# Merging the first RMSNorm stage into the conv-branch stage of an encoder block on eight cores

## The chip, the cores and the metric

The kernel runs on all eight NeuronCores of one Trainium2 chip. Each core takes one of the eight batch rows and does the same work on it; nothing is exchanged between cores. The metric is the device time of one launch in microseconds, which is that of the slowest core. A core has a matrix engine (TensorE, PE in the rows, with weight loads shown as PEld), a vector engine (VectorE, DVE), an engine for activation functions (ScalarE, ACT), a general engine (GpSimd, POOL) and a queue that here only starts transfers (SyncE, SP). The engines run side by side, each its own instructions in the order in which they were written, and wait for each other through semaphores. TensorE writes into PSUM, eight banks of 512 floats for each of the 128 partitions.

## What is computed

One layer of a hybrid encoder, on a sequence of 4096 rows of 1024 channels. What the change touches is the first line and the Conformer branch:

```python
u = rms_norm(h, norm_mix_g[l])            # per row: x * rsqrt(mean(x*x) + 1e-6) * g
proj = u @ w_in[l]
conv_a, conv_gate, q, k, v, gate_logits = jnp.split(proj, split_idx, axis=-1)

z = conv_a * jax.nn.sigmoid(conv_gate)
z = depthwise_conv(z, conv_dw_w[l], conv_dw_b[l])      # 31 taps, centred
z = jax.nn.silu(layer_norm(z, conv_ln_g[l], conv_ln_b[l]))
conv_out = z @ w_conv_out[l]
```

After it come windowed attention, the merge of the branches, a second RMSNorm and a conv feed-forward layer, and a last RMSNorm. They are the same in both kernels.

## The kernel before

The program is a row of stages, each with buffers of its own. At the end of a stage `drain_dmas` and `emit` let all engines meet before the next begins. Within a stage a small scheduler (`Sched`) notes for each buffer who wrote and read it last, and gives each operation the waits that follow. It does not reorder: an engine does its operations in the order in which the Python code issues them, so the order of the calls is the order in each queue. Nearly every operation is recorded in a helper, which is why the profile puts it on the helper's line: L193 is `ACT`, L196 `TT` (two tensors), L203 `TS` on POOL and L200 on DVE (tensor and scalar), L207 `STT` (multiply and add), L217 `MEMSET`, L224 `MM` (matmuls), L232 `TRS` (transposes), L239 `DMA`.

**First stage, the norm.** The 32 tiles i of 128 rows are loaded into four buffers `xt` by SP. `rms_stats` (L282) squares a tile on ACT (the square itself goes to `junk`, its sum to `ssq`), takes the root on ACT, the reciprocal on DVE, and scales the tile into one of two bf16 buffers `xs` on POOL. `rms_tr` (L298) transposes the scaled tile on TensorE into a PSUM bank, bank 0 or 1 in turns. `rms_back` (L305) multiplies that bank by the gain and copies it to `uT` on DVE, the transposed and normed input [128, 8, 4096] in bf16 that all later stages read. Tile i is squared in one pass of the loop, transposed in the next, copied in the one after.

**Second stage, the conv branch.** First `z` (two buffers) is cleared on DVE. The 1024 channels go in eight blocks c of 128. For a block, POOL starts the transfers of the weights `wa` and `wg`, and `build_dg` writes 31 diagonal matrices of the taps on DVE (block 0's at the start, those of the next block in step 3). Then ten steps follow (L380). In step tt below 8, TensorE multiplies A(tt) (eight matmuls with `wa`) and G(tt) (eight with `wg`) for 512 columns, ACT takes the sigmoid of G into `sg`, and DVE multiplies A and `sg` into `z`. In the same step TensorE does the conv of column tile ct = tt-2: 25 taps (`NPE_TAPS`), each one matmul with a diagonal. The other six taps are `STT` operations on DVE, which add to the same bank, and ACT adds the bias and writes `yb`. At the end of a block SP stores `yb`.

Later, the second norm uses the same three functions with `pool_pow=True`: the root is then two small operations on POOL (`t_std` and a power, `t_rstd`), and the scaling is on DVE. The trace has these forms there.

Of the kernel before, what the change touches and what calls it, by code (L numbers as in the profile page):

```python
# [13 lines left out]
S_LEN = 4096  # L14
# [123 lines left out]
def build(debug=False, nphase=99):  # L138
# [37 lines left out]
    with top:  # L176
# [105 lines left out]
        def rms_stats(src, srcB, i, tmp, pool_pow=False, pool_scale=False):  # L282
            junk, junkB, ssq, ssqB, std, stdB, rstd, rstdB, xs, xsB, TBs = tmp
            j = i % 2
            ACT(junk[:], src[:], AF.Square, [srcB], [junkB, ssqB[j]], accum=ssq[j][:])
            if pool_pow:
                TS(std[j][:], ssq[j][:], 1.0 / D, ALU.mult, [ssqB[j]], [stdB[j]], s2=1e-6, op1=ALU.add, eng="pool")
                TT(rstd[j][:], std[j][:], neghalf[:], ALU.pow, [stdB[j], constB], [rstdB[j]], eng="pool")
            else:
                ACT(std[j][:], ssq[j][:], AF.Sqrt, [ssqB[j], constB], [stdB[j]], bias=eps6[:], scale=1.0 / D)  # L290
                RECIP(rstd[j][:], std[j][:], [stdB[j]], [rstdB[j]])
            if pool_scale:
                TS(xs[j][:], src[:], rstd[j][:], ALU.mult, [srcB, rstdB[j]], [xsB[j]], s2=1.0, op1=ALU.mult,
                   eng="pool")
            else:
                TS(xs[j][:], src[:], rstd[j][:], ALU.mult, [srcB, rstdB[j]], [xsB[j]])
# [14 lines left out]

        def rms_tmp(st, TBs):
            junk = sb(st, "junk", [128, D], BF16)
            ssq = [sb(st, "ssq%d" % i, [128, 1], F32) for i in range(2)]
# [3 lines left out]
            return (junk, Buf(), ssq, [Buf(), Buf()], std, [Buf(), Buf()], rstd, [Buf(), Buf()], xs, [Buf(), Buf()], TBs)  # L318

        with ExitStack() as st:  # L320
            xt = [sb(st, "xt%d" % i, [128, D], F32) for i in range(4)]
            xtB = [Buf() for _ in range(4)]
            tmp = rms_tmp(st, (0, 1))
            for i in range(34):
                if i < 32:
                    DMA("sp", [(xt[i % 4][:], x_d[i * 128:(i + 1) * 128, :])], xtB[i % 4], (), [xtB[i % 4]])
                    rms_stats(xt[i % 4], xtB[i % 4], i, tmp, pool_scale=True)
                if 1 <= i <= 32:
                    rms_tr(i - 1, tmp)
                if i >= 2:  # L330
                    rms_back(i - 2, V_G1, tmp)
            if debug:
                DMA("sp", [(dap(u_dbg, 0, [[S_LEN, 128], [128 * S_LEN, 8], [1, S_LEN]]), uT[:])], uTB[0], uTB, [])
            S.drain_dmas()
            S.emit()
        if nphase <= 0:
            return nc

# [8 lines left out]
        with ExitStack() as st:  # L347
# [14 lines left out]
            A_, G_, Y_ = (0, 1), (2, 3), (4, 5, 6)  # L362
            NPE_TAPS = 25
            def build_dg(cc):
# [4 lines left out]
            for c in range(8):  # L369
                b = c % 2  # L370
                DMA("pool", [(wa[b][:], w_a_d[c])], waB[b], (), [waB[b]])
                DMA("pool", [(wg[b][:], w_g_d[c])], wgB_[b], (), [wgB_[b]])
# [7 lines left out]
                for step in range(10):  # L380
                    tt = step
                    if step == 3 and c + 1 < 8:
                        build_dg(c + 1)
# [10 lines left out]
                    if 0 <= ct < 8:  # L394
# [5 lines left out]
                        for k in range(NPE_TAPS, 31):  # L400
# [3 lines left out]
                            [PB[yk], vecsB], [ybB[b]], bias=vcol(V_CB + c), multi=True)  # L404
                DMA("sp", [(y_scr.ap()[c * 128:(c + 1) * 128, :], yb[b][:])], ybB[b], [ybB[b]], [yscrB[c]])
            S.drain_dmas()
            S.emit()
# [680 lines left out]
```

How the kernel before makes its waits and increments, by code:

```python
                def body(e, items=items):  # L120
                    for waits, fn, key in items:
                        for k, v in waits:
                            e.wait_ge(semobjs[k], v)
                        if fn is None:
                            continue
                        if key[0] == "e":
                            fn(e).then_inc(semobjs[key], 1)
                        else:
                            fn(e, semobjs[key])
# [107 lines left out]
            def fn(e, sem):  # L237
                for o, i in pairs:
                    e.dma_start(out=o, in_=i).then_inc(sem, 16)
```

## Time and profile before

| | us |
|---|---|
| median of 2 runs | 3371.27 (3369.07 to 3373.48) |
| the profiled execution, its own time | 3370.08 |
| its span, first to last instruction, slowest core | 3368.5 |
| spans of the eight cores | 3351.3 to 3368.5 |
| TensorE busy | 3071.1 (91% of the span) |
| VectorE busy | 1708.0 (51%) |
| ScalarE busy | 1001.4 (30%) |
| GpSimd busy | 397.8 (12%) |

The profile shows one execution on the slowest core. Its 40 slices are 84 us each; TensorE is busy for three tenths of the first and nine tenths or more of the next six, which belong to the conv branch. A busy TensorE is not one at its peak, since matmuls overlap and their ends are modelled; the distance between the starts of two groups of matmuls is the better measure of their pace. In a timeline a row is a group of like instructions: start, duration, engine, line, operation, what is written from what, shapes, count, and in brackets how long the engine had been idle and what it waited for.

### The profile page before, as it was taken

Reading aid. Unit: us, or ns where it says so; the run is one execution under the profiler, and the core shown is the slowest. Engines: PE = TensorE matmul, PEld = TensorE weight load, DVE = VectorE, ACT = ScalarE, POOL = GpSimd, SP = SyncE. Lnnn points to the kernel's source line nnn. Section 1 sums busy time; section 2 is a strip of 40 time slices with the busy share of each in tenths; the row PEclk is TensorE's granted clock in tenths of the full one; section 3 lists DMA queues with packets and bytes.
Section 4 is the critical chain, followed back from the end, with each engine's and each line's share of the span. In section 5 each row is a group of like instructions: output and inputs, shape, how many; then the busy total and the mean of one; then the engine's idle time right before and its main releaser. Section 6 shows DMA issues by size and latency. Waiting matters only on the chain. (4 is left out here: it accounts for less than half of the span.)

```text
span 3368.5 us, 43929 instructions; the slowest of 8 cores (3351.3 to 3368.5 us)
## 1 busy us (share of the span) xinstructions
PE 3071.1 (91%) x14888; PEld 1388.2 (41%) x14888; DVE 1708.0 (51%) x2498; ACT 1001.4 (30%) x1682; POOL 397.8 (12%) x301
## 2 busy tenths in 40 slices
PE   3999999899999798998989399979999999998999
PEld 2444444334444343443433144434444444443444
DVE  5666666522222146647466334456666666663222
ACT  5111111123333234637364422222222222221111
POOL 4000000064342200000000033310000000000000
PEclk9999999999999887778786599989999999999999
DMA  6313010012121321211210354535211211225553
GB/s 206 60 39 57 20 25 14 34 68 79 54 81 39 61 28 26 40 27 35 32 32 14 77 161 150 154 97 107 57 39 39 56 38 41 54 63 166 181 181 134
DMA packets 203001, 241.31 MB, mean 72 GB/s; under 512 B 108448, under 2 KB 159776, under 8 KB 197408
## 3 DMA queue, kind: packets, MB, share of 16 engines
q1 hardware_dynamic: 187088, 198.13, 19.3%
q0 software_dynamic: 15696, 40.38, 7.8%
q8 instruction: 125, 2.05, 0.3%
q14 instruction: 92, 0.75, 0.1%
HBM read 188.47 MB, written 90.37 MB: 83 GB/s over the span
## 5 line engine op out<-in xcount | busy, mean ns | idle before, releaser
L224 PE MATMUL ps<-t_z,t_dg 128*128 128x512 bf16 x1600 | 353.8, 379 | 0.0
L207 DVE SCALAR_TENSOR_TENSOR ps<-t_z,t_vecs,ps 128x512 f32<-128x512 bf16 x384 | 289.7, 755 | 122.1 <-PE ps L224 86.9
L224 PE MATMUL ps<-t_uT,t_wua 128*128 128x512 bf16 x1408 | 334.3, 380 | 6.1 <-DMA t_wua<-w_ua 6.1
L224 PE MATMUL ps<-t_uT,t_wuv 128*128 128x512 bf16 x1408 | 334.6, 381 | 3.6 <-DVE t_uv L211 3.6
L224 PE MATMUL ps<-t_wd,t_actt 128*128 128x512 bf16 x1408 | 306.5, 381 | 10.3 <-PEq L112 8.9
L663 PE MATMUL ps<-t_pT,t_vb 128*128 128x128 bf16 (+2 forms) x1280 | 222.8, 300 | 77.2 <-DVE t_pT L196 62.9
L193 ACT ACTIVATE t_pT<-ps 128x512 bf16<-128x512 f32 (+1 forms) x404 | 223.7, 573 | 135.5 <-PE ps L224 103.8
L193 ACT ACTIVATE t_sa<-ps,t_vecs 128x512 f32<-128x512 f32 x176 | 121.0, 687 | 428.1 <-DVE ps L207 428.1
L211 DVE CAST t_uv<-ps 128x512 bf16<-128x512 f32 x176 | 122.2, 695 | 229.3 <-PE ps L224 229.3
L224 PEld LDWEIGHTS ps<-t_z,t_dg 128*128 128x128 bf16 x1600 | 155.4, 97 | 190.6
L224 PEld LDWEIGHTS ps<-t_wd,t_actt 128*128 128x128 bf16 x1408 | 138.2, 98 | 178.6 <-issue 14.3
L224 PEld LDWEIGHTS ps<-t_uT,t_wua 128*128 128x128 bf16 x1408 | 137.9, 98 | 173.4 <-issue 8.0
L224 PEld LDWEIGHTS ps<-t_uT,t_wuv 128*128 128x128 bf16 x1408 | 138.1, 98 | 171.5 <-issue 6.7
L224 PE MATMUL ps<-t_uT,t_wq 128*128 128x512 bf16 x768 | 197.1, 403 | 12.0 <-DMA t_wq<-w_q 12.0
L224 PE MATMUL ps<-t_wv,t_uT 128*128 128x512 bf16 x768 | 175.3, 390 | 17.1 <-ACT t_vt L193 17.1
L224 PE MATMUL ps<-t_uT,t_wk 128*128 128x512 bf16 x768 | 184.3, 383 | 0.0
L193 ACT ACTIVATE t_yb<-ps,t_vecs 128x512 bf16<-128x512 f32 x64 | 44.0, 687 | 462.4 <-DVE ps L207 462.4
L211 DVE CAST t_kT<-ps 128x512 bf16<-128x512 f32 x96 | 66.4, 692 | 213.1 <-PE ps L224 213.1
L663 PEld LDWEIGHTS ps<-t_pT,t_vb 128*128 128x128 bf16 (+1 forms) x1280 | 102.1, 117 | 168.9 <-issue 157.2
L196 DVE TENSOR_TENSOR t_pT<-t_pT,t_E 128x512 bf16<-128x512 bf16 (+1 forms) x340 | 134.2, 405 | 49.4 <-ACT t_pT L193 45.9
L207 DVE SCALAR_TENSOR_TENSOR t_ab<-ps,t_vecs,t_sa 128x512 bf16<-128x512 f32 x176 | 132.2, 751 | 52.9 <-ACT t_sa L193 52.9
L224 PE MATMUL ps<-t_uT,t_wgBt 128*128 128x512 bf16 x512 | 123.1, 384 | 31.9 <-DMA t_wgBt<-w_gB 31.9
(114 smaller groups left out, 3903.4 us busy)
## 6 DMA issues: line engine op xcount, KB each, us to landing
t_xt<-x SPq DMA_DIRECT2D x64, 512.0 KB, 4.9
act_scr<-t_ab SPq DMA_DIRECT2D x22, 1024.0 KB, 3.9
t_actt<-act_scr SPq DMA_DIRECT2D x14, 1408.0 KB, 11.2
h_scr<-t_hT SPq DMA_DIRECT2D x32, 512.0 KB, 5.3
t_ht<-h_scr SPq DMA_DIRECT2D x32, 512.0 KB, 3.9
out<-t_ot SPq DMA_DIRECT2D x32, 512.0 KB, 2.7
v_scr<-t_vt SPq DMA_DIRECT2D x32, 390.0 KB, 2.5
y_scr<-t_yb SPq DMA_DIRECT2D x8, 1024.0 KB, 4.0
```

Source lines behind the costliest of these rows:

```text
L193: S.op("act", lambda e: e.activation(out=out, in_=in_, func=func, **kw), reads, writes, multi)
L196: S.op(eng, lambda e: e.tensor_tensor(out=out, in0=in0, in1=in1, op=op), reads, writes, multi)
L207: S.op("dve", lambda e: e.scalar_tensor_tensor(out=out, in0=in0, scalar=scalar, in1=in1, op0=op0, op1=op1), reads, writes, multi)
L211: S.op(eng, lambda e: e.tensor_copy(out=out, in_=in_), reads, writes, multi)
L224: ins = e.matmul(out, lhsT=l, rhs=r, start=(start and i == 0), stop=(stop and i == n - 1))
L663: S.op("pe", lambda e: e.matmul(out, lhsT=l, rhs=r_, start=start, stop=True, skip_group_check=True), reads, [PB[bkb]], True)
```

## The change

The stage of the norm is gone as a stage of its own. Its buffers and its calls move into the conv branch, into block 0 alone. `rms_advance(upto)` does the passes of the old loop up to pass `upto`, and step tt of block 0 begins with `rms_advance(4 * tt + 9)`. So ten passes stand ahead of A(0), four ahead of each A(tt) of steps 1 to 5, and in step 6 the last four, of which two still square a tile.

In detail:
- `xt` has two buffers instead of four. Tile i+2 is loaded when tile i is scaled.
- There is no `junk`: the Square writes its unwanted result into `xs`, the buffer that the scaled tile takes after it.
- The root is on POOL (`pool_pow=True`). Even tiles are scaled on POOL, odd tiles on DVE.
- Both parities are transposed into bank 7, and `rms_back(i - 2)` now comes ahead of `rms_tr(i - 1)`.
- In block 0, `NPE_TAPS` is 29, so two taps are left for DVE; the other blocks keep 25 and six.
- The clearing of `z`, the first weights and the first diagonals, which came behind the norm, now stand ahead of it.

```diff
         def rms_stats(src, srcB, i, tmp, pool_pow=False, pool_scale=False):
             junk, junkB, ssq, ssqB, std, stdB, rstd, rstdB, xs, xsB, TBs = tmp
             j = i % 2
-            ACT(junk[:], src[:], AF.Square, [srcB], [junkB, ssqB[j]], accum=ssq[j][:])
+            if junk is None:
+                ACT(xs[j][:], src[:], AF.Square, [srcB], [xsB[j], ssqB[j]], accum=ssq[j][:])
+            else:
+                ACT(junk[:], src[:], AF.Square, [srcB], [junkB, ssqB[j]], accum=ssq[j][:])
...
-        with ExitStack() as st:
-            xt = [sb(st, "xt%d" % i, [128, D], F32) for i in range(4)]
-            xtB = [Buf() for _ in range(4)]
-            tmp = rms_tmp(st, (0, 1))
-            for i in range(34):
...
             for b in range(2):
                 MEMSET(z[b][:], 0.0, zB[b])
             A_, G_, Y_ = (0, 1), (2, 3), (4, 5, 6)
-            NPE_TAPS = 25
+            xt = [sb(st, "xt%d" % i, [128, D], F32) for i in range(2)]
+            xtB = [Buf(), Buf()]
+            tmp0 = rms_tmp(st, (7, 7), lean=True)
+            rms_done = [0]
+
+            def loadx(i):
+                if i < 32:
+                    DMA("sp", [(xt[i % 2][:], x_d[i * 128:(i + 1) * 128, :])], xtB[i % 2], (), [xtB[i % 2]])
+
+            def rms_advance(upto):
+                while rms_done[0] <= min(upto, 33):
+                    i = rms_done[0]
+                    if i < 32:
+                        rms_stats(xt[i % 2], xtB[i % 2], i, tmp0, pool_pow=True, pool_scale=(i % 2 == 0))
+                        loadx(i + 2)
+                    if i >= 2:
+                        rms_back(i - 2, V_G1, tmp0)
+                    if 1 <= i <= 32:
+                        rms_tr(i - 1, tmp0)
+                    rms_done[0] += 1
+
+            loadx(0)
+            loadx(1)
...
             for c in range(8):
                 b = c % 2
+                NPE_TAPS = 29 if c == 0 else 25
...
                 for step in range(10):
                     tt = step
+                    if c == 0:
+                        rms_advance(4 * tt + 9)
```

Three places show how the queues change. The first is ACT in steps 2 and 3 of block 0 (`sg` is the sigmoid, `yb` the end of a conv tile, and an operation that writes `xs` and `ssq` is a Square; `s_pe` and the like are the semaphores of the engines waited for, `d6` and `d7` those of the loads). Before:

```order
L193 ACTIVATE t34_sg0<-ps 128x512 [waits s_pe,s_dve,s_act]
L193 ACTIVATE t36_yb0<-ps,t2_vecs 128x512 [waits s_dve,d5]
L193 ACTIVATE t35_sg1<-ps 128x512 [waits s_pe,s_act]
L193 ACTIVATE t36_yb0<-ps,t2_vecs 128x512 [waits s_dve]
L193 ACTIVATE t34_sg0<-ps 128x512 [waits s_pe,s_act]
```

Now, from the sigmoid of step 2 to the `yb` of step 3:

```order
L193 ACTIVATE t21_sg0<-ps 128x512 [waits s_pe]
L193 ACTIVATE t23_yb0<-ps,t2_vecs 128x512 [waits s_dve,d5]
L193 ACTIVATE t33_xs0,t27_ssq0<-t25_xt0 128x1024 [waits d6,s_pool,s_act]
L193 ACTIVATE t34_xs1,t28_ssq1<-t26_xt1 128x1024 [waits d7,s_pe,s_pool,s_act]
L193 ACTIVATE t33_xs0,t27_ssq0<-t25_xt0 128x1024 [waits d6,s_pe,s_pool,s_act]
L193 ACTIVATE t34_xs1,t28_ssq1<-t26_xt1 128x1024 [waits d7,s_pe,s_dve,s_pool,s_act]
L193 ACTIVATE t22_sg1<-ps 128x512 [waits s_pe]
L193 ACTIVATE t23_yb0<-ps,t2_vecs 128x512 [waits s_dve]
```

The four Squares of a step stand between the `yb` of the step before and the step's own sigmoid, and they wait for `s_pe`, TensorE, too.

The second place is DVE at the same steps (`uT` is the copy of `rms_back`, `xs1` the scaling of an odd tile, `dg1` the diagonals of block 1). Before:

```order
L196 TENSOR_TENSOR t26_z0<-ps,t34_sg0 128x512 [waits s_pe,s_act]
L207 SCALAR_TENSOR_TENSOR ps<-t26_z0,t2_vecs,ps 128x512 [waits s_dve,s_pe]
L207 SCALAR_TENSOR_TENSOR ps<-t26_z0,t2_vecs,ps 128x512 [waits s_dve] x5
L196 TENSOR_TENSOR t33_dg1<-t3_ident,t2_vecs 128x3968
L196 TENSOR_TENSOR t26_z0<-ps,t35_sg1 128x512 [waits s_pe,s_act]
L207 SCALAR_TENSOR_TENSOR ps<-t26_z0,t2_vecs,ps 128x512 [waits s_pe]
```

Now:

```order
L196 TENSOR_TENSOR t13_z0<-ps,t21_sg0 128x512 [waits s_pe,s_act]
L207 SCALAR_TENSOR_TENSOR ps<-t13_z0,t2_vecs,ps 128x512 [waits s_dve,s_pe]
L207 SCALAR_TENSOR_TENSOR ps<-t13_z0,t2_vecs,ps 128x512 [waits s_dve]
L196 TENSOR_TENSOR t1_uT<-ps,t2_vecs 128x8x128
L200 TENSOR_SCALAR t34_xs1<-t26_xt1,t32_rstd1 128x1024 [waits d7,s_pool,s_act]
L196 TENSOR_TENSOR t1_uT<-ps,t2_vecs 128x8x128 [waits s_pe] x2
L200 TENSOR_SCALAR t34_xs1<-t26_xt1,t32_rstd1 128x1024 [waits d7,s_pool,s_act]
L196 TENSOR_TENSOR t1_uT<-ps,t2_vecs 128x8x128 [waits s_pe]
L196 TENSOR_TENSOR t20_dg1<-t3_ident,t2_vecs 128x3968
L196 TENSOR_TENSOR t13_z0<-ps,t22_sg1 128x512 [waits s_pe,s_act]
```

Four copies and two scalings now stand between the tap operations of one step and the `z` of the next.

The third place is TensorE, from the conv of step 2 to that of step 3. Before:

```order
L224 MATMUL ps<-t26_z0,t32_dg0 128x512 x25
L224 MATMUL ps<-t1_uT,t28_wa0 128x512 x8
L224 MATMUL ps<-t1_uT,t30_wg0 128x512 x8
L224 MATMUL ps<-t26_z0,t32_dg0 128x512 x25
L224 MATMUL ps<-t1_uT,t28_wa0 128x512 x8
```

Now:

```order
L224 MATMUL ps<-t13_z0,t19_dg0 128x512 x29
L232 MATMUL ps<-t3_ident,t34_xs1 128x128 x8
L232 MATMUL ps<-t3_ident,t33_xs0 128x128 x8
L232 MATMUL ps<-t3_ident,t34_xs1 128x128 x8
L232 MATMUL ps<-t3_ident,t33_xs0 128x128 x8
L224 MATMUL ps<-t1_uT,t15_wa0 128x512 x8
L224 MATMUL ps<-t1_uT,t17_wg0 128x512 x8
L224 MATMUL ps<-t13_z0,t19_dg0 128x512 x29
```

The transposes of four tiles stand between a conv and the A of the next step.

## Rows read from the trace of the kernel before

**Rows 1.** Busy time by stretch: us, then each engine, clock, DMA share, GB/s.
```profile
0.00:80.00 80.00, 32.36 (x256) 24.75 (x256) 44.64 (x73) 46.33 (x97) 36.73 (x38) 1.00 0.71 214
...
95.00:158.00 63.00, 63.00 (x293) 28.33 (x292) 39.92 (x50) 7.16 (x12) 3.17 (x6) 1.00 0.25 39
```

**Rows 2.** Timeline of the start, and from the last transposes to A(2).
```profile
4.32 0.39 DVE L200 TENSOR_SCALAR t_VW<-t_DW 128x448 f32<-128x448 f32 x1
...
78.02 1.01 PE L232 MATMUL ps<-t_ident,t_xs 128*128 128x128 bf16 x8 [0.55 <-POOL t_xs L203]
79.14 1.23 DVE L196 TENSOR_TENSOR t_uT<-ps,t_vecs 128x1024 bf16<-128x1024 bf16 x1 [0.34 <-PE ps L232]
...
81.58 3.50 DVE L217 MEMSET t_z<- 128x4126 bf16 x1 [1.22 <-PEq L112]
...
85.33 3.19 PE L224 MATMUL ps<-t_uT,t_wa 128*128 128x512 bf16 x8 [6.31 <-DMA t_wa<-w_a]
...
89.30 4.23 DVE L196 TENSOR_TENSOR t_dg<-t_ident,t_vecs 128x3968 bf16<-128x3968 bf16 x1
...
90.09 1.89 PE L224 MATMUL ps<-t_uT,t_wa 128*128 128x512 bf16 x8
90.33 1.28 ACT L193 ACT_TABLE_LOAD   x1 [14.46 <-PE ps L224]
...
91.63 0.60 ACT L193 ACTIVATE t_sg<-ps 128x512 f32<-128x512 f32 x1
...
93.45 0.68 DVE L196 TENSOR_TENSOR t_z<-ps,t_sg 128x512 bf16<-128x512 f32 x1
...
94.27 1.89 PE L224 MATMUL ps<-t_uT,t_wa 128*128 128x512 bf16 x8 [0.57 <-DVE t_z L196]
```

**Rows 3.** Loads of x, issue to landing: first 80 us, then 1900 to 2250.
```profile
DMA to landing us min/median/max: 3.7/5.2/9.0
...
DMA to landing us min/median/max: 3.8/4.5/41.0
```

**Rows 4.** Groups by line, first 90 us: count, busy us, mean ns, idle before.
```profile
L203 POOL TENSOR_SCALAR t_xs<-t_xt,t_rstd 128x1024 bf16<-128x1024 f32 x32 | 35.8, 1117 | 39.5 <-DVE t_rstd L214 31.0 <-PE ps L232 4.5 <-DMA t_xt<-x 3.9
```

**Rows 5.** Timeline of the second norm: one tile's statistics, and eight transposes.
```profile
1969.36 1.06 ACT L193 ACTIVATE t_junk<-t_hT 128x1024 bf16<-128x1024 f32 x1 [4.92 <-DVE t_hT L196]
...
1970.68 0.19 POOL L203 TENSOR_SCALAR t_std<-t_ssq 128x1 f32<-128x1 f32 x1 [3.97 <-ACT t_junk L193]
1971.02 0.57 POOL L196 TENSOR_TENSOR t_rstd<-t_std,t_neghalf 128x1 f32<-128x1 f32 x1
1971.69 0.75 DVE L200 TENSOR_SCALAR t_xs<-t_hT,t_rstd 128x1024 bf16<-128x1024 f32 x1 [2.43 <-POOL t_rstd L196]
...
1976.33 0.61 PE L232 MATMUL ps<-t_ident,t_xs 128*128 128x128 bf16 x8
```

**Rows 6.** Timeline of block 0 in steady state, and the start of block 1.
```profile
111.99 1.89 PE L224 MATMUL ps<-t_uT,t_wa 128*128 128x512 bf16 x8
...
115.44 5.57 PE L224 MATMUL ps<-t_z,t_dg 128*128 128x512 bf16 x25
...
120.85 1.89 PE L224 MATMUL ps<-t_uT,t_wa 128*128 128x512 bf16 x8
121.12 5.06 DVE L207 SCALAR_TENSOR_TENSOR ps<-t_z,t_vecs,ps 128x512 f32<-128x512 bf16 x6 [0.84 <-PE ps L224]
...
126.27 0.69 ACT L193 ACTIVATE t_yb<-ps,t_vecs 128x512 bf16<-128x512 f32 x1 [6.79 <-DVE ps L207]
126.86 0.59 ACT L193 ACTIVATE t_sg<-ps 128x512 f32<-128x512 f32 x1
...
158.24 1.89 PE L224 MATMUL ps<-t_uT,t_wa 128*128 128x512 bf16 x8
```

**Rows 7.** ACT's groups by line, 1968 to 2240 us (two of the three).
```profile
L193 ACT ACTIVATE t_gb<-ps,t_vecs 128x512 f32<-128x512 f32 x54 | 36.6, 678 | 40.8 <-PE ps L224 40.8
L193 ACT ACTIVATE t_junk<-t_hT 128x1024 bf16<-128x1024 f32 x32 | 33.8, 1057 | 161.5 <-DVE t_hT L196 161.5
```

More of the change, by code:

```diff
@@ L310, in rms_back, with rms_tmp @@
                [PB[TB], vecsB], [uTB[i // 4]], multi=True)
-        def rms_tmp(st, TBs):
-            junk = sb(st, "junk", [128, D], BF16)
+        def rms_tmp(st, TBs, lean=False):
+            junk = None if lean else sb(st, "junk", [128, D], BF16)
             ssq = [sb(st, "ssq%d" % i, [128, 1], F32) for i in range(2)]
@@ L318, in rms_tmp @@
             return (junk, Buf(), ssq, [Buf(), Buf()], std, [Buf(), Buf()], rstd, [Buf(), Buf()], xs, [Buf(), Buf()], TBs)
-        with ExitStack() as st:
-            xt = [sb(st, "xt%d" % i, [128, D], F32) for i in range(4)]
-            xtB = [Buf() for _ in range(4)]
-            tmp = rms_tmp(st, (0, 1))
-            for i in range(34):
[L325 to L337, printed above, removed]
         yscrB = [Buf() for _ in range(8)]
@@ L405, in build @@
                 DMA("sp", [(y_scr.ap()[c * 128:(c + 1) * 128, :], yb[b][:])], ybB[b], [ybB[b]], [yscrB[c]])
+            if debug and nphase <= 1:
+                DMA("sp", [(dap(u_dbg, 0, [[S_LEN, 128], [128 * S_LEN, 8], [1, S_LEN]]), uT[:])], uTB[0], uTB, [])
             S.drain_dmas()
```

## The prediction

> **What bounds the kernel now.** I read three views in this order. The busy time by stretch shows a first stage of 80 us in which TensorE works 32.4 us and moves nothing but transposes, and a stage from 95 us on in which it works all the time [rows 1]. In the timeline the reader is to see where the one ends and the other begins: the last transposes at 78.02, their copy to `uT` at 79.14, then the cleared `z` and the first weights, and the first matmul of channel block 0 at 85.33 [rows 2]. The first matmul of block 1 starts at 158.24 [rows 6]. So 158.2 us is what the norm and block 0 cost together, and everything the change touches lies ahead of that moment. Behind it the instructions are the same, so the sum is the start of block 1 after the change less 158.2.
>
> I number the 32 row tiles i and the steps of block 0 tt (step tt multiplies A(tt) and G(tt), then the conv of column tile tt-2).
>
> **What the change takes away.** The 85.3 us ahead of A(0) are gone, and nine tiles of norm stand in their place. The conv of block 0 uses 29 taps on TensorE instead of 25. VectorE does two tap operations instead of six, which do not bound here: in steady state it waits for TensorE ahead of each group of six [rows 6].
>
> **What it adds: a ring.** In the new order the Square of tile i writes its waste into `xs[i%2]`. So it must wait until the transposes of tile i-2 have read that buffer. All transposes use bank 7, so those of tile i-1 wait for the copy (back) of tile i-2. Within a step the ACT queue has the four Squares behind the step's last `yb`, the DVE queue has the copies behind the tap operations, and the PE queue has the four transposes ahead of the next A. `yb` and tap operations wait for the conv that TensorE has just finished. Thus the four tiles of a step cannot start while the matmuls run: they run after them, in the gap.
>
> The links of the ring, from rows:
> - Copy to `uT` 1.23; from the end of a DVE operation to the matmul that waited for it 0.14 (`z` ends 94.13, A(2) starts 94.27); from the start of eight transposes to the copy that waited for them 1.12 (78.02 to 79.14) [rows 2]. **One link is 2.49 us.**
> - From the start of a Square to the end of the DVE scaling 3.08 (1969.36 to 1971.69, and 0.75), with the two small POOL operations in between, which is the form that the change uses for odd tiles [rows 5]. With 0.1 for the handover to ACT (as the 0.09 between tap operations and `yb` [rows 6]), **one statistics piece is 3.18 us**. POOL starts 1.32 after the Square and is done at 2.23 [rows 5]; for an even tile its own scaling of 1.12 follows [rows 4], which ends at 3.35.
>
> A step's gap, counted from D, the end of the last tap operation: back, transposes (2.49); Square of the first odd tile from 2.6, whose POOL part has to wait 0.13 because POOL is with the even tile until 0.7 + 3.35 = 4.05 (its Square follows `yb`, which starts 0.09 behind D and holds ACT for 0.59 [rows 6]); scaling ends at 5.8; two links (10.8); the second odd Square, scaled at 14.0; one link, and A may start at 16.45. In short, 4 x 2.49 + 2 x 3.18 + 0.13 = **16.45 us**. In the step with only tiles 30 and 31 left it is 3 x 2.49 + 3.18 + 0.13 = 10.8.
>
> **The matmuls in between.** After such a gap sixteen A and G matmuls took 4.76 (85.33 to 90.09, right behind the sparse transposes [rows 2]); in the middle of dense work 3.45 (111.99 to 115.44 [rows 6]). I take 4.76 for the steps that follow a gap. A tap costs 0.2164 (25 in 115.44 to 120.85), so 29 cost 6.28; the taps on DVE begin 0.27 behind and cost 0.84 each (5.06 for six) [rows 6].
>
> **The sum.**
> - Start. VectorE is done with its constants at 4.71 [rows 2]. Clearing `z` twice and building the first diagonals, which stood at 81.58 to 93.53, now stand ahead of the scaling of tile 1: 4.71 + 11.95 = 16.7. Scaled at 17.4. Tile 3 is loaded into the same buffer only now. The trace has such loads with two buffers in the later norm at 3.8 to 4.5 us (shortest and median) and in the first stage with four buffers at 3.7, 5.2 and 9.0 (longest) [rows 3]. I take 4.5, the median of the case that is nearest, two buffers. Square of tile 3 at 22.0. Two tiles then take 2 x 2.49 + 3.18 = 8.16: Square of tile 9 at 46.5. With 3.08 and one link A(0) starts at **52.1**, which is 33.2 ahead of before.
> - Steps 0 and 1, still without conv: 4.76, sigmoid 0.1 + 0.6, `z` 0.1 + 0.69, gap 16.45, or 22.7 each: A(2) at 97.5.
> - Steps 2, 3 and 4: 4.76 + 6.28 + 0.27 + 1.69 + 16.45 = 29.45 each: A(5) at 185.9.
> - Step 5: 13.0 + 10.8: A(6) at 209.7. Step 6: 11.04: A(7) at 220.7. Then 3.45 and three convs (18.84): block 1 starts at **243.0**, against 158.24.
>
> That is +84.8 us. On the profiled execution's own 3370.1 us, which is 1.2 below the median of the runs shown, this gives **3455 us**, or +2.5% against either.
>
> **Edits at nothing.** The diagonals of block 1 (4.28) lie beside A and G of step 3, which are 4.76 long, and nothing needs them for 100 us; without that cover they would cost their 4.3 once. The weights of block 1 now stand on POOL's queue behind the last power operation, which ends near D + 5 of step 5 or 204 us; they are wanted at 243. If that cover went, it would be some 6 us, as the wait ahead of 85.33 [rows 2]. The loads of x stand on SP's queue ahead of block 0's store of `yb`, and all of them have left by then.
>
> **A rule against the change.** The new order puts Square and Sigmoid in turns on ACT. In the second norm the trace has 32 Squares among 54 Sigmoids with no table load between them [rows 7], so I price it at nothing. The Trainium skill's page ScalarE: Activation LUTs (Table sets: the hidden batching unit) says to batch calls by table set, and does not list Square with the sigmoid set; What ACT_TABLE_LOAD costs gives 2.66 us for a switch. By that rule, with eight switches on the path (ahead of the first Square of a gap, six times, and of the sigmoids of steps 0 and 1), the sum would be 21 us longer, 3476. The trace does not agree with it for this pair.
>
> **Bounds of what the trace doesn't show.** Below: the eight transposes took 1.01 in the first stage but 0.61 among dense matmuls [rows 2, 5]. If they and the sixteen matmuls ran at the faster pace, 30 links on the path lose 0.4 each and seven steps 1.31 each, 21 us together: 3434. Above: if all sixteen matmuls ran like the first eight (3.19 [rows 2], so 6.4), seven steps gain 1.6, and loads at 5.2 add 3: 3470.
>
> **The rivals.**
> - *It overlaps as the change says.* Then only the start and TensorE's own work count: 52.1 + 8 x 3.45 + 8 x 6.28 + 23 x 0.61 for the transposes = 143.9, or 14.3 less than before: 3356. For it: the first stage takes a tile every 2.2 us, 8.9 for four, less than the 9.7 of a step's matmuls. Against it: the Squares stand behind `yb` in ACT's queue. It decides only if nearly all of a gap is hidden; each gap must lose 2.5 us before the total is within 2%. Chance 0.05.
> - *TensorE stays at its fast pace* through the gaps: 3434. For it: transposes at 0.61 exist. Against: the first stage had eight transposes every 2.2 us and they took 1.01; here they are sparser. Chance 0.10.
> - *Loads pace the ring*, at 9.0 us: each of the first five gaps is longer by 4.0 (5.8 + 9.1 against 10.9), the start by 16.6: 3492. Against: only two loads are in flight instead of four. Chance 0.06.
> - *The conv runs at the slow pace too*: 29 taps x 0.4 is 5.3 to 5.7 more in each of five convs, and sixteen slow matmuls: 3495. For it: TensorE works less than half of a step. Against: of the 4.76 for sixteen matmuls the first eight took most, so the pace rose behind them [rows 2]. Chance 0.06.
> - *Table loads* at the one row that there is, 1.28 [rows 2], eight times: 3465. Chance 0.03.
>
> **How the numbers follow.** The forecast has 0.70, with a range of its own of 3438 to 3470. The range 3433 to 3485 leaves out the overlap, the slow loads and the slow conv, 0.17 together. Within 2% of 3371, which is about what a measurement of this kernel can tell from no change, ends at 3439: overlap and fast pace fall below it, so 0.14 for no change, 0.01 for faster, 0.85 for slower.
>
> **What would show it.** A(0) near 52 us; in block 0 some thirty us from one A to the next, with four groups of transposes spread over 16 us of TensorE idle time whose releasers are DVE copies; Squares that start after `yb`; block 1 near 243; the rest of the trace shifted by 85. I am wrong if Squares appear while the conv runs, or if the gap is under 14 us.

## The result, and the profile after

The changed kernel takes **3463.65 us** (median) against 3371.8 for the kernel before, measured beside it: a ratio of **1.0275, 95% interval 1.0263 to 1.0287**. It is slower by 2.75%. The forecast was 3455, range 3433 to 3485. Some executions are disturbed and up to 10% longer; the ratios, the profiles and the totals of the experiments are of the others.

| | before | after |
|---|---|---|
| profiled execution, us | 3370.1 | 3461.5 |
| its span (slowest core), us | 3368.5 | 3459.7 |
| TensorE busy | 3071.1 us, 91% | 3089.4 us, 89% |
| VectorE busy | 1708.0 us | 1691.8 us |
| A(0) of block 0 starts | 85.33 | 57.36 |
| block 1 starts | 158.24 | 251.98 |

Block 1 starts 93.7 us later and the profiled execution is 91.4 longer, so the whole loss lies ahead of block 1: A(0) comes 28.0 earlier, and block 0 lasts 194.6 us instead of 72.9. The busy time by stretch of the kernel after (columns as in [rows 1]) shows the kind of loss. The first row reaches to A(0), the second over block 0 but for its last 6 us, the third holds these and what follows.

```profile
0.00:57.36 57.36, 8.90 (x72) 7.03 (x73) 26.62 (x25) 12.66 (x21) 22.05 (x33) 1.00 0.46 117
57.36:246.00 188.64, 108.10 (x519) 53.10 (x518) 55.00 (x57) 33.50 (x58) 32.98 (x63) 0.72 0.28 70
246.00:330.00 84.00, 83.93 (x389) 37.62 (x387) 49.23 (x62) 11.59 (x19) 1.06 (x2) 1.00 0.30 57
```

In the second row TensorE works 108.1 of 188.6 us, and its granted clock is 0.72 where block 0 before, in steady state, had 1.00 and no idle time [rows 1]. In the third row it is back at 1.00. One step in the timeline (start, duration, engine, line, tile; in brackets the idle time before, and what ended it) shows where the idle time lies:

```profile
103.98 2.87 PE L224 MATMUL ps<-t_uT,t_wa 128*128 128x512 bf16 x8
...
108.41 6.43 PE L224 MATMUL ps<-t_z,t_dg 128*128 128x512 bf16 x29
...
114.96 1.61 DVE L207 SCALAR_TENSOR_TENSOR ps<-t_z,t_vecs,ps 128x512 f32<-128x512 bf16 x2 [4.90 <-PE ps L224]
116.48 1.22 DVE L196 TENSOR_TENSOR t_uT<-ps,t_vecs 128x1024 bf16<-128x1024 bf16 x1
116.72 0.69 ACT L193 ACTIVATE t_yb<-ps,t_vecs 128x512 bf16<-128x512 f32 x1 [7.46 <-DVE ps L207]
117.31 1.05 ACT L193 ACTIVATE t_xs<-t_xt 128x1024 bf16<-128x1024 f32 x1
...
117.85 0.61 PE L232 MATMUL ps<-t_ident,t_xs 128*128 128x128 bf16 x8 [3.00 <-DVE t_uT L196]
...
124.03 1.01 PE L232 MATMUL ps<-t_ident,t_xs 128*128 128x128 bf16 x8 [5.57 <-DVE t_uT L196]
125.14 1.23 DVE L196 TENSOR_TENSOR t_uT<-ps,t_vecs 128x1024 bf16<-128x1024 bf16 x1 [1.26 <-PE ps L232]
...
126.52 1.01 PE L232 MATMUL ps<-t_ident,t_xs 128*128 128x128 bf16 x8 [1.48 <-DVE t_uT L196]
...
132.25 1.01 PE L232 MATMUL ps<-t_ident,t_xs 128*128 128x128 bf16 x8 [4.72 <-DVE t_uT L196]
...
133.05 2.34 PE L224 MATMUL ps<-t_uT,t_wa 128*128 128x512 bf16 x5
```

The reader is to follow it from 114.96: the tap operations end at 116.57, `yb` is written, and only then, at 117.31, does the first Square of the step start. Four groups of transposes follow, at 117.85, 124.03, 126.52 and 132.25, and all of them waited for a copy on DVE. A(3) starts at 133.05, 16.48 us after the tap operations. The waits by pair, summed over 57 to 230 us (total, times, longest), say the same of all gaps:

```profile
PE ps L232 <- DVE t_uT L196: 80.5, 23, 5.6
...
ACT t_xs L193 <- PE ps L232: 37.9, 16, 5.4
```

The first row is TensorE ahead of transposes: 80.5 us in 23 waits, just about the idle time of the block (188.6 less 108.1). The second is the other half of the ring: Squares that wait until transposes have read the buffer into which they write their waste.

### The profile page after: what moved, and what is told of

It is laid out like the page before. It is cut to its first block and busy times, and to the rows that moved or that the text cites. A ratio compares the mean times of both kernels' runs of the same rounds, so it can differ in the third digit from the quotient of the medians.

```text
span 3459.7 us, 43863 instructions; the slowest of 8 cores (3445.6 to 3459.7 us)
## 1 busy us (share of the span) xinstructions
PE 3089.4 (89%) x14920; PEld 1394.1 (40%) x14920; DVE 1691.8 (49%) x2450; ACT 991.2 (29%) x1649; POOL 410.7 (12%) x349
## 5 line engine op out<-in xcount | busy, mean ns | idle before, releaser
L207 DVE SCALAR_TENSOR_TENSOR ps<-t_z,t_vecs,ps 128x512 f32<-128x512 bf16 x352 | 265.6, 754 | 146.9 <-PE ps L224 115.5
L224 PEld LDWEIGHTS ps<-t_uT,t_wua 128*128 128x128 bf16 x1408 | 137.9, 98 | 173.5 <-issue 8.1
L224 PE MATMUL ps<-t_uT,t_wq 128*128 128x512 bf16 x768 | 195.6, 401 | 10.8 <-DMA t_wq<-w_q 10.8
L232 PE MATMUL ps<-t_ident,t_xs 128*128 128x128 bf16 x512 | 51.5, 261 | 137.2 <-DVE t_uT L196 117.4
L675 PEld LDWEIGHTS ps<-t_pT,t_vb 128*128 128x128 bf16 (+1 forms) x1280 | 102.5, 117 | 169.6 <-issue 157.9
```

Of the source, the lines that this page charges most:

```text
L207: S.op("dve", lambda e: e.scalar_tensor_tensor(out=out, in0=in0, scalar=scalar, in1=in1, op0=op0, op1=op1), reads, writes, multi)
L224: ins = e.matmul(out, lhsT=l, rhs=r, start=(start and i == 0), stop=(stop and i == n - 1))
L232: ins = e.transpose(o, i, ident)
L675: S.op("pe", lambda e: e.matmul(out, lhsT=l, rhs=r_, start=start, stop=True, skip_group_check=True), reads, [PB[bkb]], True)
```

## The experiments

All kernels compute the whole reference. "Block 1" is the start of block 1 on the slowest core of the profiled execution, "total" its time. After: 251.98 and 3461.5. All but the last experiment rest on one execution. For the scatter: those of the changed kernel lie between 3461.2 and 3466.1, and its eight cores reach block 1 at 250.8 to 252.9.

### Why A(0) was later than forecast: the setup on DVE

The second clearing of `z` moves to step 1, the first diagonals behind the passes of step 0.

```diff
-            for b in range(2):
-                MEMSET(z[b][:], 0.0, zB[b])
+            MEMSET(z[0][:], 0.0, zB[0])
...
-                if c == 0:
-                    build_dg(0)
...
                         rms_advance(4 * tt + 9)
+                        if tt == 0:
+                            build_dg(0)
+                        if tt == 1:
+                            MEMSET(z[1][:], 0.0, zB[1])
```

> The second buffer of z is cleared in step 1 and the first diagonals are built in step 0, both behind the norm's passes, instead of ahead of them; nothing else is changed. Ring theory: the 5.3 us by which A(0) came later than forecast (57.4 instead of 52.1) are POOL's first small operation, which took 7.00 us while DVE cleared and built; without that work beside it, it takes about 0.2, the Square of tile 3 moves from 26.6 to about 19.3, A(0) from 57.4 to about 50, block 1 from 252.0 to about 244.7, total about 3454. Rival: the later landing of the first x (ACT began at 7.9 instead of 6.2) caused it; then POOL's first operation stays long, and A(0) moves by less than 2.

Measured: A(0) at 49.99, block 1 at 244.24, total 3453.2, as expected. First the start of the kernel after, then of this one:

```profile
5.50 3.50 DVE L217 MEMSET t_z<- 128x4126 bf16 x1 [0.81 <-issue]
...
9.80 3.50 DVE L217 MEMSET t_z<- 128x4126 bf16 x1 [0.81 <-DMA t_xt<-x]
...
10.49 7.00 POOL L203 TENSOR_SCALAR t_std<-t_ssq 128x1 f32<-128x1 f32 x1 [6.86 <-ACT t_xs L193]
...
13.22 4.23 DVE L196 TENSOR_TENSOR t_dg<-t_ident,t_vecs 128x3968 bf16<-128x3968 bf16 x1
...
20.70 0.75 DVE L200 TENSOR_SCALAR t_xs<-t_xt,t_rstd 128x1024 bf16<-128x1024 f32 x1 [3.26 <-POOL t_rstd L196]
...
26.60 1.06 ACT L193 ACTIVATE t_xs<-t_xt 128x1024 bf16<-128x1024 f32 x1 [1.07 <-POOL t_rstd L196]
```

```profile
10.40 0.19 POOL L203 TENSOR_SCALAR t_std<-t_ssq 128x1 f32<-128x1 f32 x1 [6.77 <-ACT t_xs L193]
...
19.72 1.06 ACT L193 ACTIVATE t_xs<-t_xt 128x1024 bf16<-128x1024 f32 x1 [1.53 <-DMA t_xt<-x]
```

The same operation on one column, `t_std`, took 7.00 us on POOL while DVE did the second clearing of `z` and built `t_dg`, and ended 0.04 after `t_dg` did; with the two out of the way it took 0.19. Two different things are delayed in the kernel after: DVE's own queue, which the forecast had counted, and POOL, which it had taken to run beside DVE (the scaling at 20.70 waited 3.26 us for it). The Trainium skill, GPSIMD Engine Reference (Key points), says that GpSimd shares its SBUF interfaces with VectorE and contends with DVE instructions in a 2-port perf mode or with two SBUF inputs. The diagonals have two SBUF inputs, and the trace agrees for them. A clearing by itself does not hold POOL: on core 4 of the same execution `t_std` ran from 8.77 inside the first clearing (5.51 to 9.01) and took 0.19. Yet the hold begins before the diagonals do: here at 10.49, 2.7 us ahead of their start at 13.22, and on core 1 already at 9.43, ahead of the second clearing, with the same end at 17.49. What holds POOL in that time is open; the run moved the second clearing and the diagonals together and does not part them.

### Which number of taps the gap counts from

```diff
-                NPE_TAPS = 29 if c == 0 else 25
+                NPE_TAPS = 25
```

> Only the number of taps: block 0 multiplies 25 taps on TensorE and six on VectorE, as the kernel before did; everything else as in the changed kernel. Theory (the gap counts from the end of the tap operations, since yb, the Squares and the copies stand behind them): a conv is 0.87 us shorter (four matmuls at 0.2164), the tap operations 3.37 longer (four at 0.84), so steps 2 to 5 are 2.5 longer each, step 6 and the three convs at the end 0.87 shorter each: block 1 at 252.0 + 10.0 - 3.5 = 258.5, total 3468. Rival (the tap operations are hidden, as they were in the steady state of the kernel before): eight convs shorter by 0.87, block 1 at 245, total 3455.

Measured: block 1 at 256.45, total 3466.2. From A(0) to block 1 it is 200.5 us against 194.6 after, +5.9 where +6.5 was expected. Leaving DVE two taps instead of six is thus worth 6 us to the changed kernel, because the gap starts at the end of the tap operations. The rival (hidden, -7) falls.

### One buffer of the ring at a time

Three runs, each with one edit: a waste buffer of its own for the Squares (in the space of `wv`, which is loaded in block 4); banks 6 and 7 for the transposes in turns, with two banks left for the conv of block 0; four x buffers.

```diff
# own waste buffer
+            tmp0 = (wv[:, 0, 0:D], Buf()) + tmp0[2:]
...
# two banks
-            tmp0 = rms_tmp(st, (7, 7), lean=True)
+            tmp0 = rms_tmp(st, (6, 7), lean=True)
...
-                        yk = Y_[ct % 3]
+                        yk = Y_[ct % 2] if c == 0 else Y_[ct % 3]
...
# four x buffers
+            xt = [xt[0][:], xt[1][:], cap(wv.bitcast(F32)[:, 2, 0:1], [[1, D]]),
+                  cap(wv.bitcast(F32)[:, 4, 0:1], [[1, D]])]
...
-                        loadx(i + 2)
+                        loadx(i + 4)
```

> Only the Square's waste goes to a buffer of its own again, so that a Square no longer waits for the transposes of two tiles before. Ring theory: bank 7 and the two buffers of x still close the ring (load of the third tile of a step at about 8.5, its Square, scaling, copy, transposes): gap about 16.2 instead of 16.5, block 1 about 249, total about 3459. Rival, that this wait alone makes the ring: gap about 13 or less, block 1 below 235, total below 3445.

> Only x has four buffers again (two of them in the space that the value weights take later), and tile i+4 is loaded when tile i is scaled. Ring theory: in a gap the Squares wait for the transposes of two tiles before, not for loads, so four buffers alone shorten a gap by less than 0.5; A(0) about 57 and block 1 about 250 as in the changed kernel, total about 3460. Rival, that loads pace the norm: block 1 falls by 20 or more, total 3440 or less.

> Only the transposes go to banks 6 and 7 in turns again (the conv of block 0 uses banks 4 and 5), so that those of a tile no longer wait for the copy of the tile before. Ring theory: the first odd Square starts at 1.9 instead of 2.6 and the third tile's Square is held by its load (two buffers) until 8.6; gap about 13.2 instead of 16.5, block 1 about 230, total about 3440. Rival, that the bank is no part of the ring: no change, block 1 about 252.

| edit | block 1 | step A(2) to A(3) | total |
|---|---|---|---|
| after | 251.98 | 29.1 | 3461.5 |
| own waste | 249.52 | 29.7 | 3452.2 |
| four x buffers | 249.91 | 29.1 | 3470.9 |
| two banks | 225.50 | 27.5 | 3432.9 |

Totals also carry what lies behind block 0, so I compare by block 1. Loads don't pace the ring: four buffers move block 1 by 2.1 us, all of it ahead of A(0), which comes 2.65 earlier (54.71). The waste buffer alone moves it by 2.5. Within each of these two runs the cores lie 3 to 6 us apart (246.9 to 249.9, and 243.5 to 249.5): both are small and ahead of every core of the kernel after, but which is the larger can't be told. The waits of the run with its own waste buffer, in the same window, show why it gains so little:

```profile
PE ps L232 <- DVE t_uT L196: 79.1, 23, 5.6
...
ACT t_wv L193 <- DMA t_xt<-x: 34.7, 10, 5.7
```

The Squares no longer wait for the transposes, they wait for x instead (34.7 us; the kernel after has no wait for a load in this window), and TensorE waits for the copies as before, 79.1 against 80.5. Two banks take 26.5 us out, and TensorE's wait changes its name: it is now that for the scaled tile.

```profile
PE ps L232 <- POOL t_xs L203: 50.1, 11, 5.8
```

### All three together

> Only the ring is cut, the place of the passes is as in the changed kernel: the Square writes its waste to a buffer of its own (in the space that the value weights take later), transposes go to banks 6 and 7 in turns (the conv of block 0 then uses two banks), and x has four buffers again. Ring theory: the four Squares of a step run back to back behind yb; POOL and DVE then set the gap, about 9.5 instead of 16.5; A(0) near 37, steps 0 and 1 about 16, steps 2 to 4 about 22.7, block 1 near 191, total about 3400. Rival, that the place behind yb is all of it: the gap stays near 16, only the start is shorter, block 1 near 235, total about 3445.

The edit is the three above in one kernel. Measured: A(0) at 38.29, block 1 at 188.65 (2.4 earlier than expected), total 3407.5 (7 above, see the last section). Singly the three gave 2.5, 2.1 and 26.5, together 63.3: a ring is as slow as the slowest way around it, and an edit alone hands the wait to another link, as the waits of two of the three runs show. The gap of step 2 is now 9.45 (from 79.67 to 89.12):

```profile
78.06 1.61 DVE L207 SCALAR_TENSOR_TENSOR ps<-t_z,t_vecs,ps 128x512 f32<-128x512 bf16 x2 [4.84 <-PE ps L224]
...
79.83 0.69 ACT L193 ACTIVATE t_yb<-ps,t_vecs 128x512 bf16<-128x512 f32 x1 [7.40 <-DVE ps L207]
80.41 1.04 ACT L193 ACTIVATE t_wv<-t_wv 128x1024 bf16<-128x1024 f32 x1
...
89.12 3.19 PE L224 MATMUL ps<-t_uT,t_wa 128*128 128x512 bf16 x7
```

What is left stands in the order: the Square starts at 80.41, still behind `yb`. So the buffers account for some 7 of a gap's 16.5 us; whether the place in the queues accounts for the rest, the next runs tell.

### The place alone

The passes of a step stand between five pieces of its conv instead of ahead of A, six passes instead of ten ahead of A(0); buffers as after.

```diff
...
+                            cuts = (0, 6, 12, 18, 24, NPE_TAPS)
+                            for p in range(5):
+                                MM(bank(yk), [... for k in range(cuts[p], cuts[p + 1])],
+                                   rd, [PB[yk]], start=(p == 0), stop=(p == 4), multi=(p > 0))
+                                if p < 4:
+                                    rms_advance(4 * tt + 6 + p)
```

> Only the place of the passes is changed: six ahead of A(0) instead of ten, and the four of a step stand behind its A and G, one between each two of five pieces of the conv's taps (6, 6, 6, 6, 5), so that they no longer stand behind yb. Buffers and banks are as in the changed kernel. Ring theory: four tiles still take 16.5 us through the ring, more than a step's matmuls, so a step of 29.5 becomes about 24 (A and G 5, sigmoid and z 1.5, ring 16.5, last taps 1.1); A(0) near 41, block 1 near 224, total about 3434. Rival, that the place behind yb is all of it: the passes then hide under the matmuls, steps with a conv take about 12.2, block 1 near 171, total about 3380.

Measured: A(0) at 39.55, block 1 at 222.40, total 3432.5, as the ring says and far from the rival's overlap. Steps 2 to 5 take 25.3, 23.5, 23.7 and 24.0 us.

```profile
111.48 4.29 DVE L196 TENSOR_TENSOR t_dg<-t_ident,t_vecs 128x3968 bf16<-128x3968 bf16 x1
...
113.88 1.05 ACT L193 ACTIVATE t_xs<-t_xt 128x1024 bf16<-128x1024 f32 x1
...
115.18 0.63 POOL L203 TENSOR_SCALAR t_std<-t_ssq 128x1 f32<-128x1 f32 x1 [10.64 <-ACT t_xs L193]
...
117.64 0.61 PE L232 MATMUL ps<-t_ident,t_xs 128*128 128x128 bf16 x8 [3.05 <-DVE t_uT L196]
...
122.92 0.68 PE L232 MATMUL ps<-t_ident,t_xs 128*128 128x128 bf16 x8 [3.37 <-DVE t_uT L196]
```

Now the Square (113.88) starts behind the sigmoid and long before the conv ends, yet TensorE waits ahead of each group of transposes (3.05 and 3.37 here) and the pieces of conv stand between. With the small buffers, work in the gap is mostly traded for gaps in the work: 17.8 of the 29.6 us gained are the earlier A(0), with four passes fewer ahead of it; steps 2 to 4 gain 3.8, 6.3 and 6.6, and step 6, into which the last passes now fall, gives back 7.5. The diagonals of block 1, which the prediction had at nothing, hold DVE here until 115.77, and POOL's `t_std` with it (to 115.81, 0.63 instead of 0.19).

### TensorE kept busy

Matmuls of no use (16 or 4, into the bank that A clears) ahead of each group of transposes in steps 1 to 6.

```diff
...
+                            for nk in range(4 if i % 2 else 1):
+                                MM(bank(A_[rms_hot[0] % 2]),
+                                   [(wa[0][:, kc, :], uT[:, kc, 0:512]) for kc in range(4)],
+                                   [waB[0], uTB[0]], [PB[A_[rms_hot[0] % 2]]])
                         rms_tr(i - 1, tmp0)
...
```

> In steps 1 to 6 TensorE does matmuls of no use ahead of each tile's transposes (16 ahead of those that wait for an odd tile's statistics, 4 ahead of the others), into the bank that the next A clears; the result is not touched. Ring theory: this takes away only the slow pace behind the idle time: A and G of steps 1 to 6 go from 5.0 to 5.9 us to about 3.5, the transposes from 1.01 to 0.61; the gaps keep about 15; block 1 near 231, total about 3441. Rival, that the slow pace of TensorE is the greater part of the 91 us: block 1 at 205 or earlier, total below 3415.

Measured: block 1 at 234.55, total 3443.7, within 4 us of the expectation. A and G took 3.45 again (126.05 to 129.50), where the kernel after has 4.4 to 6.2. The stretch from A(0) to block 1:

```profile
57.51:234.55 177.04, 148.55 (x771) 67.94 (x770) 56.54 (x58) 34.20 (x59) 33.01 (x63) 0.96 0.31 80
```

The granted clock is 0.96 instead of 0.72. So the faster pace brings back 17.4 of the 93.7 us (step 0 had no such matmuls, so its part is not in it); the gaps stay: that of step 2 is still 15.7 us (110.33 to 126.05), partly filled with matmuls that nobody needs.

### Everything but the order

Own waste, two banks, four x buffers, passes between the pieces, and `z` cleared only at its ends:

```diff
-                MEMSET(z[b][:], 0.0, zB[b])
+                MEMSET(z[b][:, 0:15], 0.0, zB[b])
+                MEMSET(z[b][:, S_LEN + 15:], 0.0, zB[b])
```

> Everything together: own buffer for the waste, two banks, four buffers of x, the passes between the pieces of the conv as in the run on position, six passes ahead of A(0), and only the 30 border columns of z are cleared, since the others are written anyway. Ring theory: loads at 2.2 us a tile pace the start, then TensorE does: A(0) about 22, steps 0 and 1 about 9, steps 2 to 5 about 13, block 1 about 127, that is 31 ahead of the kernel before, total about 3339. Rival, that hiding is impossible since DVE and ACT queue the two works one behind the other: steps stay above 18, block 1 above 155, total about 3370 or more.

Measured: A(0) at 23.80, block 1 at 156.10, total 3376.5. The expectation of 127 was wrong by 29, and block 1 and the total came out as the rival had said (above 155, 3370 or more), though its steps above 18 did not: steps 0 to 2 took 17.2 each, steps 3 to 5 14.8 to 15.1.

```profile
58.19 3.57 PE L224 MATMUL ps<-t_uT,t_wa 128*128 128x512 bf16 x8 [1.64 <-DVE t_uT L196]
...
64.23 0.60 ACT L193 ACTIVATE t_sg<-ps 128x512 f32<-128x512 f32 x1 [11.61 <-PE ps L224]
64.72 1.05 ACT L193 ACTIVATE t_wv<-t_wv 128x1024 bf16<-128x1024 f32 x1
...
68.52 0.61 PE L232 MATMUL ps<-t_ident,t_xs 128*128 128x128 bf16 x8 [1.40 <-POOL t_xs L203]
...
71.56 0.61 PE L232 MATMUL ps<-t_ident,t_xs 128*128 128x128 bf16 x8 [1.14 <-DVE t_uT L196]
```

A(2) starts at 58.19, but the first Square of the next tiles only at 64.72: on ACT it stands behind the sigmoid (64.23), which waits for G. Statistics and scaling then take longer than the conv piece, and the transposes at 68.52 and 71.56 have waited 1.40 and 1.14. The ring is cut, but a queue still starts it too late. A and G of these steps also ran at the slow pace, 5.72 us from 58.19 to 63.91 instead of 3.45.

### With the order

Squares, statistics and scaling of a tile stand a whole step ahead of its transposes; four scaled-tile and statistics buffers; three x buffers (the third in the unused second `yb`); the first diagonals behind the passes of step 0, those of block 1 in step 7 instead of 3. From tile 12 on POOL scales every tile. The run does not part the order from these other edits.

```diff
...
+                        for i in range(4):
+                            stats(i)
+                        for i in range(4):
+                            norm(i)
+                            stats(i + 4)
...
+                            cuts = (0, 4, 8, 12, 17, NPE_TAPS)
...
+                                if p < 4:
+                                    norm(4 * tt + 4 + p)
+                                    stats(4 * tt + 8 + p)
```

Here `stats` is Square to scaling and the next load, `norm` the transposes and the copy.

> From the run with everything but the order: the Squares of a step's tiles now stand ahead of the step's conv pieces and of its yb, a whole step before their transposes, the statistics and the scaled tile have four buffers, the waste has its own, the transposes have two banks, x has three buffers (the third in the unused second yb, so that no semaphore is added), z is cleared only at its ends, and the diagonals are built behind the first passes. All of the reference is computed. My theory (a ring of waits, cut by buffers and by the place in the queues together): A(0) near 19 us; steps 0 and 1 about 8 us each, steps 2 to 6 bound by TensorE at 3.5 for A and G, 6.3 for the conv, 2.4 for the transposes, 12.2 each with at most 1 us of waiting, so block 1 starts at 121 to 126 us and the total is 3335 to 3340 us, if the later second-norm stage has its 277 us; with its 291 us of the runs with four x buffers, 14 more. Rival one, statistics on POOL pace it (four tiles at 2.4 to 3 us): steps of 12 to 15 us, block 1 at 140, 3352. Rival two, whatever stands between the matmuls keeps TensorE slow, as in the steps 0 and 1 of the earlier run: steps of 15 to 17, block 1 at 155, no gain, 3370. On the 14 us: with three x buffers and no new semaphore, 291 again would say that the extra semaphore or buffer was not the reason; 277 would fit it but not prove it.

Measured: **3344.81 us** (median) against 3373.35 beside it, ratio **0.9915, 95% interval 0.9891 to 0.9939**. By the interval it is faster than before, by 0.6 to 1.1%; that is less than the 2% which the prediction took for what a measurement of this kernel can tell from no change. Block 1 starts at 137.91, 20.3 us ahead of before, and on each core ahead of every core of before (134.6 to 137.9 against 157.9 to 162.7).

```profile
69.60 1.89 PE L224 MATMUL ps<-t_uT,t_wa 128*128 128x512 bf16 x8
...
73.06 1.03 PE L224 MATMUL ps<-t_z,t_dg 128*128 128x512 bf16 x4
...
73.92 0.61 PE L232 MATMUL ps<-t_ident,t_xs 128*128 128x128 bf16 x8
...
74.37 1.03 PE L224 MATMUL ps<-t_z,t_dg 128*128 128x512 bf16 x4
...
81.11 1.89 PE L224 MATMUL ps<-t_uT,t_wa 128*128 128x512 bf16 x8
```

```profile
69.60:115.65 46.05, 46.05 (x310) 24.67 (x309) 28.13 (x28) 19.61 (x34) 26.13 (x42) 1.00 0.50 149
```

From A(3) to A(7) TensorE works 46.05 of 46.05 us, 11.51 a step, at a granted clock of 1.00. Eight transposes among dense matmuls cost 0.45 (73.92 to 74.37). So POOL's statistics do not pace these steps, as rival one had it, though its block 1 at 140 lies nearer than my 121 to 126. My step of 12.2 was too long and my start too short: A(0) at 27.91 instead of 19, and 15.0, 12.4 and 14.4 for steps 0 to 2, together 13.5 more than expected. Of these 13.5, 8.0 are A and G at the slow pace (6.3, 5.7 and 6.3 instead of 3.45), which is what rival two had feared; TensorE also waited for copies, 3.99 ahead of A(1). Two causes are seen in the start. The copies stand behind the scaling of tile 3 in DVE's queue, at 19.07, because I wrote all four `stats` ahead of the first `norm`; and the Squares wait for x with three buffers.

```profile
16.77 1.06 ACT L193 ACTIVATE t_wv<-t_xt 128x1024 bf16<-128x1024 f32 x1 [2.81 <-DMA t_xt<-x]
...
19.07 0.75 DVE L200 TENSOR_SCALAR t_wv<-t_xt,t_more 128x1024 bf16<-128x1024 f32 x1 [4.56 <-POOL t_more L196]
...
21.10 2.14 PE L232 MATMUL ps<-t_ident,t_wv 128*128 128x128 bf16 x16 [5.43 <-DVE t_uT L196]
```

## Why the prediction was right

**Which work bounds what.** Right: the four tiles run in the gap and not beside the matmuls. Squares start behind `yb`, and TensorE waits for copies. The rival of the overlap fell in the first trace, and the place alone didn't bring it about.

**The ring's links.** The gaps of steps 2, 3 and 4 are 16.48, 16.43 and 16.45 us (forecast 16.45), that of step 5 is 10.80 (10.8). One link is 2.49 (transposes at 124.03, copy 125.14, transposes 126.52). That the sum fits to a few hundredths is in part luck, since two of its terms miss by 0.3 to 0.4 in opposite directions. In step 3 (D is 146.45) POOL took up the first odd tile 1.76 behind its Square (148.94 to 150.70) instead of 1.32 + 0.13, and the tile was scaled at D + 6.12 instead of 5.8. At the end A(4) followed the last scaling by 2.08 (160.80 to 162.88) instead of a link of 2.49: A starts 0.80 behind the transposes ahead of it (162.08), where the forecast took the 1.12 of a copy.

**The start.** Mis-sized: A(0) 52.1, measured 57.36. The step that failed is "4.71 + 11.95 = 16.7": it counted DVE's queue alone and let POOL work beside it. DVE was free at 17.45, but POOL was held 7.00 us, so that the scaling of tile 1 began at 20.70 and tile 3's Square came at 26.60 instead of 22.0; the other 0.6 lie in the three pairs of tiles behind it. With the setup moved, A(0) came at 49.99.

**A and G after a gap.** Mis-sized: 4.76. The one row that I had [rows 2] stood behind transposes every 2.2 us; behind a sparser gap all eight of A ran at the slow pace (3.42 from the first of A to the first of G, at every step but A(2), where it was 2.70) and part of G:

```profile
57.36 3.62 PE L224 MATMUL ps<-t_uT,t_wa 128*128 128x512 bf16 x8
60.78 2.29 PE L224 MATMUL ps<-t_uT,t_wg 128*128 128x512 bf16 x8
...
162.88 3.62 PE L224 MATMUL ps<-t_uT,t_wa 128*128 128x512 bf16 x8
...
193.17 3.62 PE L224 MATMUL ps<-t_uT,t_wa 128*128 128x512 bf16 x8
...
251.98 0.38 PE L224 MATMUL ps<-t_uT,t_wa 128*128 128x512 bf16 x1
```

To the conv it was 4.43 at A(2), 5.25, 5.69 and 5.90 at A(3) to A(5), 5.43 at A(6); from the sigmoids of steps 0 and 1, 5.70 and 6.20. Over the seven steps that is 5.3 more than seven times 4.76. The bound of 6.4 held. The rival of the fast pace fell with it, and so did that of the slow conv: 29 taps took 6.27 (223.45 to 229.72).

**The sum.** The start is 5.3 late and steps 0 to 6 together 3.7 (A and G 5.3 more, the gaps of steps 0 and 1 shorter by 0.8 and 0.4, small rests): block 1 at 251.98 instead of 243.0. Both errors go the same way. The total of the profiled execution is only 6.5 above the forecast because what lies behind block 0 came 2.3 shorter than before, which the forecast had no reason for.

**At nothing.** Taps: as said they do not bound in the steady state of before; in the ring they do, and the two that are left stand in the sum (0.27 + 1.69). Table loads: up to block 1 ACT has one table load, the first, with 32 Squares in turns with 8 Sigmoids, so the row of before [rows 7] decided. The Trainium skill, ScalarE: Activation LUTs (Table sets: the hidden batching unit), names members of the sigmoid set and leaves the list open; it does not say that Square needs another set. The 21 us rested on that reading of the list, and they did not come. Weights of block 1: block 1 starts without a wait. Diagonals of block 1: at 132.02, they hold nothing here (DVE waits 2.96 us behind them for the next sigmoid), but their cover is thin; with the passes moved they delayed DVE and POOL (above).

**Loads.** Right: x lands as with two buffers [rows 3], 4.3 instead of the 4.5 taken, and four buffers change little.

```profile
DMA to landing us min/median/max: 3.5/4.3/7.5
```

## What to carry to other kernels

Before work is moved beside other work, follow its buffers and its place in every in-order queue: if the first instruction of the moved chain stands behind the last one of the work that is to hide it, nothing overlaps, however free the engines look. Buffers of a ring pay together and hardly alone (2.5, 2.1 and 26.5 us apart, 63.3 together), and moving the work without them mostly trades one wait for another (29.6 us, 17.8 of them by the earlier A(0)); count from the start of the first instruction in each queue. The version that did all of it was 0.85% faster than before instead of 2.75% slower; how much of that is the order alone was not run apart.

## What the runs showed of the hardware that I had not expected

- A POOL operation on one column took 7.00 us beside DVE's second clearing and its building of diagonals, and ended 0.04 after them (0.04 too under the diagonals of the run on the place); it took 0.19 without them, and 0.19 inside the first clearing on another core. An engine that is "free" by its queue was not.
- TensorE's matmuls of 512 columns run at one of two paces, 0.427 us each (eight of A in 3.42) and 0.216. The granted clock reads 0.50 over A(1) (80.25 to 83.67) and 1.00 over a conv (108.41 to 114.70), its levels of 1.2 and 2.4 GHz. At A(0) it reads 1.00 at the slow pace (57.36 to 60.78), so there the reading and the pace do not agree. After each gap A began at the slower pace; useless matmuls in the gaps (clock 0.96) brought back 17.4 us. In the fastest kernel the first three steps still show A at the slow pace.
- In the three runs with four x buffers a far later stage, the second norm from its first to its last gate matmul, lasted 290.7 to 292.0 us on the slowest core, against 276.2 to 278.0 in the other kernels with the change; it is so on every core (288.4 to 292.0 against 275.5 to 279.1). The tile `t_att` of the run with four x buffers alone has a wait there that the changed kernel does not have (who waited, us, times):

```profile
  PE ps L224: 17.1, 1
```

Its load is issued at the same point of SP's queue in both kernels. Each added x buffer brings a semaphore of its own; in the fastest kernel, with three x buffers and no added semaphore, the stage lasted 277.2. Why a buffer in block 0 costs 14 us there is open; it was not tried apart, and the totals of those three runs contain it.
